# A streaming-encoder block on eight cores: S5 between the attention's slots, the gates in a stage behind it

## What was changed

The three stages and their barriers become one, `stage2`. A plan made when the program is built gives each attention slot a number of S5 matmuls, which follow the slot's own in TensorE's program; the gate blocks come behind the last attention slot and use all eight PSUM banks. S5 has two buffers for its inputs where it had three, and they lie in tiles of the gate stage; their loads, the gate weights and the y stores go out from GpSimd's queue. GpSimd's elementwise work and the ScalarE square move to VectorE. Keys and values come in chunks of 1024 in four buffers; the score tile has two buffers where it had three, and the exp's output three where it had four.

```diff
-        s5(K)
-        nc.all_engine_barrier()
-        attn(K)
-        nc.all_engine_barrier()
-        phase3(K)
+        stage2(K)
     return nc
...
+def plan():
...
+    order = [("S", 0), ("W", 0)]
+    for g in range(32):
+        if g + 1 < 32:
+            order += [("S", g + 1), ("W", g + 1)]
+        order.append(("Y", g))
...
+    size = {"S": (2, 0.22), "W": (2, 0.22), "Y": (7, 0.11), "T": (8, 0.06), "glu": (4, 0.22), "ua": (4, 0.22), "ub": (4, 0.22)}
...
+    def rate(s):
+        return (0.22 if s < 250 else 0.24) if s <= W.NSLOT else 0.95
...
+        if key == ("za", 0, 0):
+            slot, credit = W.NSLOT + 2, 0.0
...
+        if kind == "Y":
+            ready = max(ready, due["x", key[1]] + 3)
...
+def stage2(K):
...
-        Kb = [sb(f"a_K{i}", [KR, T], BF16) for i in range(NKV)]
-        Vb = [sb(f"a_V{i}", [128, 64, 65], BF16) for i in range(NKV)]
-        Qb = [sb(f"a_Q{i}", [KR, 512], BF16) for i in range(NKV)]
-        pT = [sb(f"a_pT{i}", [128, 1024], BF16) for i in range(4)]
+        Kc = [sb(f"a_K{i}", [KR, 1024], BF16) for i in range(NKV)]
+        Vc = [sb(f"a_V{i}", [128, 8, 65], BF16) for i in range(NKV)]
+        Qb = [sb(f"a_Q{i}", [KR, 512], BF16) for i in range(3)]
+        pT = [sb(f"a_pT{i}", [128, 1024], BF16) for i in range(3)]
...
-        S = [ps(f"a_S{i}", [128, 1024]) for i in range(3)]
...
+        U = [h1[:, i * 1024:(i + 1) * 1024].rearrange("p (d n) -> p d n", d=2) for i in range(2)]
+        tb = [h1[:, 2048 + i * 1024:2048 + (i + 1) * 1024].rearrange("p (c n) -> p c n", c=2) for i in range(2)]
+        m1 = merged[:].rearrange("p k n -> p (k n)")
+        M = [m1[:, i * 1280:(i + 1) * 1280].rearrange("p (m q) -> p m q", m=10) for i in range(2)]
...
+        S = [ps(f"a_S{i}", [128, 1024]) for i in range(2)]
+        O = [ps(f"a_O{i}", [128, 512]) for i in range(2)]
+        PD = [ps(f"z_pf{i}", [128, 512]) for i in range(2)]
+        banks = [PD[0][:], PD[1][:], S[0][:, 0:512], S[0][:, 512:1024], S[1][:, 0:512], S[1][:, 512:1024], O[0][:], O[1][:]]
...
+            def s5_in(g):
+                if g >= 2:
+                    pool.wait_ge(s_pf, pf["Y", g - 2])
+                    pool.wait_ge(s_dve, dn["x", g - 2])
+                pool.dma_start(out=M[g % 2], in_=K.M_d[g]).then_inc(s_M[g % 2], 16)
+                pool.dma_start(out=U[g % 2], in_=K.U_d[g].rearrange("(d i) c n -> (i c) d n", d=2)).then_inc(s_M[g % 2], 16)
+                pool.dma_start(out=tb[g % 2], in_=K.tab_d[g]).then_inc(s_M[g % 2], 16)
...
+            s5_in(0)
+            s5_in(1)
...
+            for g in range(2, 34):
+                if g < 32:
+                    s5_in(g)
+                if g == 4:
+                    pool.dma_start(out=hTb[0][:], in_=K.hT_d[0]).then_inc(s_h[0], 16)
+                    weight(wza, K.w_in[:, C_ZA:C_ZA + 512], s_wz)
+                    weight(wzb, K.w_in[:, C_ZB:C_ZB + 512], s_wz)
+                    weight(wgl, K.w_glu, s_wz)
+                if g == 8:
+                    weight(wga, K.w_in[:, C_GA:C_GA + 1024], s_wg)
+                    weight(wgb, K.w_in[:, C_GB:C_GB + 1024], s_wg)
+                if g == 12:
+                    weight(wua, K.w_up_a, s_wu)
+                    weight(wub, K.w_up_b, s_wu)
+                    pool.dma_start(out=wo[:], in_=K.wo_d).then_inc(s_wo, 16)
+                pool.wait_ge(s_dve, dn["yo", g - 2])
+                pool.dma_start(out=K.y_d[:, (g - 2) * 16:(g - 1) * 16, :], in_=yo[g % 2][:]).then_inc(s_y5[g % 2], 16)
...
+                    if kind in ("S", "W"):
+                        g = key[1]
+                        w = 0 if kind == "S" else 1
+                        pe.wait_ge(s_M[g % 2], 48 * (g // 2 + 1))
...
+            work = dense()
+            scores(0)
+            for a in range(W.end_slot):
+                if a + 1 < NSLOT:
+                    scores(a + 1)
+                if 1 <= a <= NSLOT:
+                    outputs(a - 1)
+                for _ in range(W.n_mm[a] if a < len(W.n_mm) else 0):
+                    next(work)
...
+            def s5_scan(g):
+                settled(0)
+                v.inc(dve.tensor_tensor(out=t1, in0=t1, in1=t2, op=ALU.add))
+                settled(0)
+                v.inc(dve.tensor_tensor_scan(out=Z, data0=K.mag16[:, g:g + 1].to_broadcast([128, 512]), data1=t1, initial=0.0,
+                                             op0=ALU.mult, op1=ALU.add))
+                settled(0)
...
+                dve.wait_ge(s_pf, pf["Y", g])
+                x_, q_ = xs[g % 2], x2[g % 2]
+                settled(0)
+                v.inc(dve.tensor_copy(out=x_, in_=banks[W.bank["Y", g]]))
+                settled(0)
+                v.inc(dve.tensor_tensor(out=q_, in0=x_, in1=x_, op=ALU.mult))
+                settled(0)
+                v.inc(dve.tensor_scalar(out=q_, in0=q_, scalar1=0.044715, scalar2=1.0, op0=ALU.mult, op1=ALU.add))
+                settled(0)
+                v.inc(dve.tensor_tensor(out=q_, in0=q_, in1=x_, op=ALU.mult))
```

More of the change, by code:

```diff
@@ L968, in proj @@
         dve_prog()
[L971 to L1115, removed]
-                if g < 32:
-                    scan(g)
-                if 0 <= g - 1 < 32:
-                    arg(g - 1)
-                if 0 <= g - 2 < 32:
-                    out(g - 2)
-        sp_prog()
-        pe_prog()
-        act_prog()
-        pool_prog()
-        dve_prog()
@@ L1143, in attn_tiles @@
     return tiles
-def attn(K):
+DVE_OPS = {"h": 2, "T": 1, "t1": 1, "t2": 1, "x": 4, "arg": 4, "yo": 1, "nat": 4, "za": 2, "zb": 3, "ua": 1, "ub": 2, "o": 1, "fin": 5}
+def plan():
+    W = Ctx()
+    tiles = attn_tiles()
+    W.tiles = tiles
+    W.NSLOT = len(tiles) // 2
+    W.first = [next(i for i, t in enumerate(tiles) if t[0] * 8 + t[1] == u) for u in range(64)]
+    W.last = [W.first[u + 1] - 1 if u + 1 < 64 else len(tiles) - 1 for u in range(64)]
+    order = [("S", 0), ("W", 0)]
[3 more added lines that the diff above has]
+        order.append(("Y", g))
+    for b in range(NCH + 1):
+        if b < NCH:
+            order += [("za", b, fc) for fc in range(4)]
+        if b >= 1:
+            order += [("o", b - 1, t, fh) for t in range(4) for fh in range(2)]
+        if b < NCH:
+            for fc in range(4):
+                order += [("glu", b, fc), ("zb", b, fc)]
+            for fc in range(9):
+                if fc < 8:
+                    order += [("ga", b, fc), ("gb", b, fc)]
+                if fc > 0:
+                    order += [("ua", b, fc - 1), ("ub", b, fc - 1)]
+    size = {"S": (2, 0.22), "W": (2, 0.22), "Y": (7, 0.11), "T": (8, 0.06), "glu": (4, 0.22), "ua": (4, 0.22), "ub": (4, 0.22)}
+    dve, act = [], []
+    for u in range(64):
+        dve.append((W.last[u] // 2 + 1, 0, ("h", u // 8, u % 8)))
+    turned = [(W.last[8 * g + 7] // 2 + 3, [("T", g, 0), ("T", g, 1)]) for g in range(NCH)]
+    due = {}
+    W.units, W.bank, W.start, W.end = [], {}, {}, {}
+    W.before = {}
+    W.mm_at = []
+    slot, credit = 4, 0.0
+    on_bank = [None] * 8
+    n_mm = []
+    pending = list(order)
+    def rate(s):
+        return (0.22 if s < 250 else 0.24) if s <= W.NSLOT else 0.95
+    n = 0
+    while pending or turned:
+        if turned and (slot >= turned[0][0] or not pending or pending[0] == ("za", 0, 0)):
+            keys = turned.pop(0)
+            slot = max(slot, keys[0])
+            pending = keys[1] + pending
+        key = pending.pop(0)
+        kind = key[0]
+        if key == ("za", 0, 0):
+            slot, credit = W.NSLOT + 2, 0.0
+        late = slot > W.NSLOT + 1
+        bank = n % 2 if not late else min(range(8), key=lambda i: (due[on_bank[i]] if on_bank[i] else -1, i))
+        n += 1
+        ready = slot
+        if on_bank[bank] is not None:
+            ready = max(ready, due[on_bank[bank]])
+            W.before[key] = on_bank[bank]
+        if kind == "Y":
+            ready = max(ready, due["x", key[1]] + 3)
+        elif kind == "glu" and key[2] == 0:
+            ready = max(ready, due["nat", key[1]] + 2)
+        elif kind == "ua" and key[2] == 0:
+            ready = max(ready, due["zbe", key[1]])
+        elif kind == "o" and key[2:] == (0, 0):
+            ready = max(ready, due["mg", key[1]])
+        if ready > slot:
+            slot, credit = ready, 0.0
+        count, cost = size.get(kind, (8, 0.22))
+        for i in range(count):
+            while credit < cost:
+                slot += 1
+                credit = min(credit + rate(slot), 1.2)
+            credit -= cost
+            while len(n_mm) <= slot:
+                n_mm.append(0)
+            n_mm[slot] += 1
+            if i == 0:
+                W.start[key] = slot
+        e = slot
+        W.end[key] = e
+        W.units.append(key)
+        W.bank[key] = bank
+        on_bank[bank] = key
+        if kind in ("S", "W"):
+            due[key] = e + 1
+            dve.append((e + 1, 1, ("t1" if kind == "S" else "t2", key[1])))
+            if kind == "W":
+                due["x", key[1]] = e + 2
```

(318 more changed lines are left out.)

588 lines of the change are left out of this document (179 added, 409 removed).

## The computation

```python
def forgetting_attention(q, k, v, log_f):          # swept in 128-query blocks
    F = jnp.cumsum(log_f.astype(jnp.float32), axis=1).transpose(0, 2, 1)
    s = jnp.einsum('bqhd,bkhd->bhqk', qb, kb).astype(jnp.float32) * scale
    s = s + F[:, :, q0:kend, None] - F[:, :, None, :kend]
    p = jax.nn.softmax(causal(s), axis=-1)
    return jnp.einsum('bhqk,bkhd->bqhd', p, vb)

def s5_ssm(u, ...):                                # 32 groups of 16 channels, 64 complex states
    x_t = Abar x_{t-1} + Bbar u_t ;  y_t = Re(C x_t) + D u_t

def reference(x, c, ...):                          # BATCH 4, SEQ 8192, D_MODEL 1024, 8 heads of 64
    h = rmsnorm(x, g_norm) * (1.0 + scale[:, None, :]) + shift[:, None, :]
    q, k, v, f_logit, z_a, u, z_b, g_a, g_b = jnp.split(h @ w_in, offsets, axis=-1)
    y_a = forgetting_attention(q, k, v, log_sigmoid(f_logit + b_f)) * jax.nn.silu(z_a)
    y_b = jax.nn.gelu(s5_ssm(u, ...))
    y_b = y_b * jax.nn.sigmoid(y_b @ w_glu + b_glu) * jax.nn.silu(z_b)
    merged = jax.nn.sigmoid(g_a) * (y_a @ w_up_a) + jax.nn.sigmoid(g_b) * (y_b @ w_up_b)
    return rmsnorm(x + gate[:, None, :] * (merged @ w_out), g_final)
```

## Baseline

| | us |
|---|---|
| median of 3 runs | 2921.56 (2919.38 to 2926.05) |
| profiled execution, its time | 2940.2 |
| its span, core 1 | 2938.9 (cores 2902.4 to 2938.9) |
| busy: PE / ACT / DVE / POOL | 2219.4 / 1456.5 / 894.9 / 390.1 |
| S5 stage | 942 to 1177 |
| attention stage | 1177 to 2203 |
| gate stage: loads, then 8 blocks | 2203 to 2294, then to 2939 |

### Its profile

One profiled execution on the slowest core, in us unless ns is written; L12 is line 12 of the kernel. 1 busy time (PEld: TensorE's weight loads), 2 busy tenths in 40 slices (PEclk: granted clock), 3 DMA queues, 4 the chain that ended last, 5 costly groups with the idle time before them and its releaser, 6 DMA issues. The chain is left out here.

```text
span 2938.9 us, 48041 instructions; the slowest of 8 cores (2902.4 to 2938.9 us)
## 1 busy us (share of the span) xinstructions
PE 2219.4 (76%) x17458; PEld 1102.8 (38%) x17458; DVE 894.9 (30%) x1482; ACT 1456.5 (50%) x1814; POOL 390.1 (13%) x298
## 2 busy tenths in 40 slices
PE   4530288998871444899999999999981799999997
PEld 4410144444430121544445544444440344444443
DVE  4976433323320777100000000000000244444443
ACT  0022433333310111899997899999990232232322
POOL 0630001100000222000000000000000423332221
PEclk9855599999985665899995799999995899999998
DMA  8335434433245443443332223332309312222210
GB/s 170 94 119 171 174 113 126 147 109 116 87 96 116 140 135 117 127 111 105 97 88 72 72 83 100 88 96 77 102 2 202 106 65 80 79 79 79 79 52 35
DMA packets 131281, 301.65 MB, mean 103 GB/s; under 512 B 15288, under 2 KB 73432, under 8 KB 125032
## 3 DMA queue, kind: packets, MB, share of 16 engines
q1 hardware_dynamic: 108208, 239.18, 27.1%
q0 software_dynamic: 18240, 42.62, 6.6%
q10 hardware_dynamic: 4608, 16.78, 1.6%
HBM read 227.06 MB, written 85.20 MB: 106 GB/s over the span
## 5 line engine op out<-in xcount | busy, mean ns | idle before, releaser
L1294 ACT ACTIVATE a_pT<-a_S 128x1024 bf16<-128x1024 f32 x1056 | 979.9, 1375 | 49.4 <-PE a_S L1235 35.5
L1235 PE MATMUL a_S<-a_Q,a_K 70*128 70x512 bf16 (+3 forms) x2304 | 684.1, 383 | 12.6 <-DMA a_V<-V_d 12.5
L1272 PEld LDWEIGHTS a_O<-a_V,a_pT 128*128 128x128 bf16 x8448 | 359.8, 101 | 517.1 <-issue 506.9
L1272 PE MATMUL a_O<-a_V,a_pT 128*128 128x65 bf16 x8448 | 451.1, 198 | 68.8 <-ACT a_pT L1294 5.2
L1302 DVE RECIPROCAL a_rec<-a_O 128x4 f32<-128x4 f32 x64 | 11.7, 182 | 970.3 <-PE a_O L1272 970.3
L1550 ACT ACTIVATE z_th<-z_pf 128x512 bf16<-128x512 f32 x128 | 74.2, 598 | 244.6 <-PE z_pf L1481 213.4
L1235 PEld LDWEIGHTS a_S<-a_Q,a_K 70*128 70x128 bf16 x2304 | 161.3, 102 | 21.8 <-issue 15.8
L709 PE MATMUL p_ptr<-id_b,p_hn 128*128 128x128 bf16 x512 | 43.2, 234 | 162.6 <-DVE p_hn L861 159.2
L744 PE MATMUL p_pf<-p_hT,wk 128*128 128x512 bf16 x512 | 138.1, 431 | 15.9 <-DVE p_hT L875 15.9
L1556 POOL DMA_DIRECT2D z_wza<-w_in x1 | 0.9, 926 | 1043.1 <-POOLq L139 1043.1
L1481 PE MATMUL z_pf<-z_hT,z_wga 128*128 128x512 bf16 x512 | 125.8, 390 | 10.7 <-ACT z_th L1536 10.7
(11 more groups left out here) (244 smaller groups left out, 2757.2 us busy)
## 6 DMA issues: line engine op xcount, KB each, us to landing
p_x<-x SPq DMA_DIRECT2D x16, 2048.0 KB, 8.0
z_x<-x SPq DMA_DIRECT2D x32, 512.0 KB, 5.7
out<-z_x ACTq DMA_DIRECT2D x32, 512.0 KB, 3.2
w<-w_ada SPq DMA_DIRECT2D x12, 1024.0 KB, 5.1
M_d<-s_M SPq DMA_DIRECT2D x8, 1280.0 KB, 5.1
q_M<-M_d SPq DMA_DIRECT2D x32, 320.0 KB, 3.1
a_K<-K_d SPq DMA_DIRECT2D x8, 1120.0 KB
V_d<-p_V POOLq DMA_DIRECT2D x16, 520.0 KB, 4.9
```

Of the source, the lines that this page charges most:

```text
L1235: mm = pe.matmul(S[a % 3][:, c0:c0 + nq * 128], lhsT=k_t[:, kt * 128:(kt + 1) * 128], rhs=q_t[:, i0 * 128:(i0 + nq) * 128], start=(j == 0) ...
L1272: mm = pe.matmul(o3[:, i0 + t, :], lhsT=pT[a % 4][:, c0:c0 + 128], rhs=Vb[u % NKV][:, kt, :], start=new, stop=ends)
L1294: act.activation(out=pT[a % 4][:], in_=S[a % 3][:], func=AF.Exp).then_inc(s_exp, 1)
```

## On the chip

Change in run time: +2.3%.

The changed kernel took 2981.77 and 2993.07 us; two more runs, of 3035.87 and 3099.80 us, in which one die was granted a lower clock than the other, count in its median of 3014.47 us but are left out of the ratio. The kernel before took 2914.02 to 2926.05 us beside it. The ratio is 1.023, with a 95% interval of 1.0181 to 1.0279, so the kernel is slower, by about 67 us. The profiled execution took 2993.07 us, and its span on the slowest core, core 4, is 2992.0 us, 53 more than the 2938.9 of before; the profiled execution of before was itself some 19 us above its median.

What follows compares the result with a forecast made beforehand. ScalarE was taken to set plain attention slots, TensorE those carrying S5, with TensorE also standing for S5's loads. Terms: -235 - 80 + 45 + 165 + 50 = -55, so 2867 us, range 2765 to 2990.

Steps and rivals of the forecast that it cites:

- The S5 stage goes, -235 us: S5 as a stage of its own, with TensorE busy 106 of 235 us at clock 0.59, disappears: -235 us.
- The load wait, 165 us and 50 for the weights in the same queue: In attention with S5, two input buffers make TensorE wait 5.5 us for 30 groups, 165 us; weight bursts add about 50.
- Interleaving S5's products with attention's, 45 us: In attention's first quarter, S5's TensorE work, some 63 us at full clock, makes TensorE set the pace: 45 us over 240 slots.
- PE's slot becomes about 1.11 us: In attention slots carrying S5, TensorE's work rises from 0.846 us to about 1.11 and sets the pace.
- the feared way to end slower: TensorE gets clock 0.59 in the S5 stretch: slot nearly 1.9 us, 190 us more, 3055 us; chance of slower overall 0.27.
- A plain slot takes 0.918 us, set by ScalarE: An attention slot without S5 work takes 0.918 us, set by ScalarE at 0.914, with TensorE at 0.846.
- The gate stage, -80 us for its opening and no gain in the blocks: About 80 us of the gate stage's 91 us opening goes, as weights land during attention; its eight blocks gain nothing.
- 92% busy already: In the eight gate blocks TensorE is busy for 92% already, so no gain was counted there.

## Looking back

### Why the prediction was wrong

The forecast was 2867 us, faster by 55; the kernel came out slower by 2.3%, with 2982 and 2993 us in the two runs behind that ratio. The main cause of the slowdown: S5, which took 235 us as a stage of its own, costs 335 us between attention's slots, and 248 of those are TensorE standing for S5's input loads, with attention's products behind it in the same program. With four buffers for these inputs instead of two the wait fell to 15.5 us and the kernel to 2756.0 us, below the 2934.81 of the kernel before beside it.

- **The S5 stage goes, -235 us.** Right.
- **The load wait, 165 us and 50 for the weights in the same queue.** The mechanism was right: with two buffers the load of group g may start only when Y, the output product of group g-2, is done, and S, the first state product of group g, is the next S5 work in TensorE's program. The size was short: 215 forecast, 248 measured. The median wait is 7.7 us and not 5.5. One step of the path was left out: in GpSimd's program the y store of the group before stands ahead of the loads and waits for VectorE, so that the loads start 2.7 us (median) after Y. Then the table is issued 1.3 us after the first of the three loads and lands 4.6 us (median) after its issue. The weights were over-sized: the three waits behind their bursts are 17.0, 16.7 and 15.0 us, some 26 us over the others together.

The loads of the changed kernel, as issued (KB each, median us to landing):

```profile
z_mg<-M_d POOLq DMA_DIRECT2D x32, 320.0 KB, 3.9
...
z_hT<-tab_d POOLq DMA_DIRECT2D x32, 256.0 KB, 4.6
...
z_wub<-w_up_b POOLq DMA_DIRECT2D x1, 1024.0 KB, 18.2
```

The second up-projection weight (`z_wub`) lands 18 us after its issue where, queued behind the other weights of the gate stage, it had taken 90. The Trainium skill, "DMA: Bandwidth & Descriptors", section "Anatomy of one DMA — SWDGE (gpsimd) path", gives about 2.0 us and the bytes over 436 GB/s for a DMA from this queue; that would be an estimate of 2.6 us for a table, and the trace shows 4.6 with two other loads ahead of it.

- **Interleaving S5's products with attention's, 45 us.** Mis-sized: 335 less 248 leaves 87. The step "PE's slot becomes about 1.11 us" took full clock. In the S5 stretch the granted clock is 0.73 on the mean: after each wait TensorE runs at 1.2 GHz (a 512-column product of 0.58 us) before it is back at 2.4 GHz (0.38 us). So the feared way to end slower, a low clock in that stretch, happened in part. With four buffers the clock there is 0.93 and TensorE's busy time falls from 328 to 272 us; 65 us of idle time in smaller waits (15.5 of it still for tables) are left in the stretch, and interleaving still costs about 90 us.
- **A plain slot takes 0.918 us, set by ScalarE.** This is the step that failed outright: the number was carried over to a kernel with two score tiles, and the rest of attention was given no term at all. With two tiles TensorE has to wait for an exp before it can write the next scores, and the exps overlap less; a slot takes 0.98 us at full clock, and the 794 slots without S5 became 54 us longer. By the slot that is 794 x 0.06, 47 us; the rest is about what a longer stretch of low clock makes (0.58 over 213 us, with 169 exps; the kernel before had 0.61 over 140 us, with 116). The kernel before with two score tiles instead of three, and nothing else changed, was slower by a ratio of 1.031.
- **The gate stage, -80 us for its opening and no gain in the blocks.** Too little: it became 129 us shorter, some 38 of it in the blocks. These are TensorE's two largest waits in the blocks, first before (2374 to 2932), then after (2385 to 2960):

```profile
PE z_pf L1490 <- ACT z_th L1550: 26.2, 7, 4.0
PE z_pf L1481 <- ACT z_th L1536: 10.7, 7, 2.0
```

```profile
PE z_pf L1439 <- DVE z_ybN L1596: 3.9, 1, 3.9
PE a_S L1439 <- DVE z_ybg L1619: 2.4, 3, 1.0
```

The forecast read "92% busy already" as full; of the 45 us in which TensorE was not busy there, 37 were waits for a tanh, at two places in each of seven blocks. In the changed kernel these two waits are gone; which of its edits to the blocks removed them was not tried.

Counted together: the S5 stretch 75 us worse than forecast, later attention 54, the start 27 (18 of it outside the change), the gates 49 better. That is 107, from -55 to the +52 between the two profiled executions. Of the two runs behind the ratio one, 2981.77 us, lies in the range of 2765 to 2990, the other, 2993.07 us, and the median above it. The sum had named the largest cost and still came out on the wrong side, because two terms stood short and one was missing.

### What to carry to other kernels

Work put in between another stage's steps on the same engine brings its waits along: every wait in an in-order program then stops both. Before merging, look at what the work ahead of each product has to release, and give inputs enough buffers that the load starts a whole round earlier; here two more sets in a tile not yet in use were worth 229 us. Look as well at what stands ahead of a load in the program of the engine that issues it: here a store that waited for another engine. And a slot time measured with one number of buffers is not a constant: when a merge takes PSUM from the neighbour, the neighbour's own pace has to be estimated again.
